# The order of the 64x64 head products in a chunked RWKV recurrence

### Which function is being tuned?

```python
def rwkv7_recurrence(r, w, k, v, kk, a):
    def step(S, inp):
        r_t, w_t, k_t, v_t, kk_t, a_t = inp
        sa = jnp.einsum('bhvk,bhk->bhv', S, -kk_t)
        S = (S * w_t[:, :, None, :] + sa[..., None] * (kk_t * a_t)[:, :, None, :]
             + v_t[..., None] * k_t[:, :, None, :])
        return S, jnp.einsum('bhvk,bhk->bhv', S, r_t)
...
def peer_ffn(c, w_q, sub_keys, u_tab, v_tab):
...
    def block(args):
        xb, ib, gb = args
        u = jnp.take(u_tab, ib, axis=0)
        coef = gb * jax.nn.gelu(jnp.einsum('cd,ced->ce', xb, u), approximate=False)
        return jnp.einsum('ce,ced->cd', coef, jnp.take(v_tab, ib, axis=0))
```

### What does the change do?

From the third tile on (`q` of 4 or more) `squares` takes the four even heads first and then the four odd ones. Every call of `squares` is concerned, 15 sets of eight products in a chunk; operands, results, waits and the other products of the recurrence stay.

```diff
                 def squares(out, a, b):
-                    for i in range(PAIRS):
-                        for e in range(2):
-                            r = rows2[e]
-                            last = pe.matmul(pi[r, out, i * CH:(i + 1) * CH], a[r, i, :], b[r, i, :] if len(b.shape) == 3 else b[r, :],
-                                             start=True, stop=True)
+                    pairs = [(i, e) for i in range(PAIRS) for e in range(2)] if q < 4 else [(i, e) for e in range(2) for i in range(PAIRS)]
+                    for i, e in pairs:
+                        r = rows2[e]
+                        last = pe.matmul(pi[r, out, i * CH:(i + 1) * CH], a[r, i, :], b[r, i, :] if len(b.shape) == 3 else b[r, :],
+                                         start=True, stop=True)
                     return last
```

### What did one profiled run look like?

One profiled execution on the slowest core, in us unless ns is written; L12 is line 12 of the kernel. 1 busy time (PEld: TensorE's weight loads), 2 busy tenths in 40 slices (PEclk: granted clock), 3 DMA queues, 4 the chain that ended last, 5 costly groups with the idle time before them and its releaser, 6 DMA issues.

```text
span 3338.4 us, 42518 instructions
## 1 busy us (share of the span) xinstructions
PE 2725.0 (82%) x15770; PEld 1246.5 (37%) x15770; DVE 2381.1 (71%) x6118; ACT 535.1 (16%) x1170; POOL 1965.2 (59%) x2093
## 2 busy tenths in 40 slices
PE   9998985997999789997867787677767777777887
PEld 7877864333324233333323233233323231222112
DVE  5669888986688756886689777987798756666201
ACT  3222222110121101211011101010111101111101
POOL 1014344665666566666677667766777666667664
PEclk9998996998999899998877887787878787798899
DMA  6549998999999999999999999999999999999997
GB/s 216 186 170 315 325 357 305 385 407 386 393 372 395 396 356 407 400 407 391 409 409 408 405 394 409 409 407 396 399 409 408 406 402 409 405 396 409 409 356 314
DMA packets 385774, 1246.75 MB, mean 373 GB/s; under 512 B 40672, under 2 KB 75616, under 8 KB 384800
## 3 DMA queue, kind: packets, MB, share of 16 engines
q0 software_dynamic: 294912, 1073.87, 82.2%
q1 hardware_dynamic: 90656, 170.17, 14.2%
HBM read 1217.01 MB, written 26.87 MB: 373 GB/s over the span
## 4 chain that ended last, share of the span: by engine, by line
DMA 25%; PE 16%; POOL 9%; DVE 8%; issue 4%; ACT 0%; SPq 0%; POOLq 0%; ACTq 0%; DVEq 0%
DMA e_u<-in_u_tab,e_idx 11%; PE e_acc L1400 5%; DMA e_late<-in_u_tab,e_idx 5%; DMA e_v<-in_v_tab,e_idxT 4%; POOL e_v L1029 3%; PE e_pd L1323 3%; DMA e_late<-in_v_tab,e_idxT 3%; POOL e_u L1021 3%; DVE e_u L2335 3%; PE e_pd L1236 2%; PE e_pl L1488 2%; POOL e_late L1029 1%; POOL e_late L1021 1%; DMA e_side<-h_after_experts 1%; DVE e_late L2335 1%
## 5 line engine op out<-in xcount | busy, mean ns | idle before, releaser
L2335 DVE CUSTOM_DVE_ANT_0 e_u<-e_u,e_c 128x1024 f32<-128x1024 f32 x776 | 942.9, 1216 | 403.8 <-DMA e_u<-in_u_tab,e_idx 384.0
L1021 POOL DMA_INDIRECT e_u<-in_u_tab,e_idx x776 | 746.1, 962 | 691.6 <-DVE e_dots L2335 327.6
L1400 PE MATMUL e_acc<-e_v,e_wd 128*32 128x512 f32 x2792 | 824.6, 691 | 248.4 <-DMA e_v<-in_v_tab,e_idxT 233.6
L1029 POOL DMA_INDIRECT e_v<-in_v_tab,e_idxT x711 | 674.5, 949 | 323.1 <-issue 163.4
L2335 DVE CUSTOM_DVE_ANT_0 e_late<-e_late,e_c 128x1024 f32<-128x1024 f32 x248 | 301.1, 1215 | 138.5 <-DMA e_late<-in_u_tab,e_idx 136.2
L1488 PE MATMUL e_pl<-e_late,e_v 128*128 128x512 f32 x608 | 334.0, 646 | 37.6 <-DMA e_v<-in_w_in 14.2
L1400 PEld LDWEIGHTS e_acc<-e_v,e_wd 128*32 128x32 f32 x2792 | 110.3, 115 | 658.2 <-DMA e_v<-in_v_tab,e_idxT 449.0
L1021 POOL DMA_INDIRECT e_late<-in_u_tab,e_idx x248 | 238.3, 961 | 191.3 <-DVE e_dots L2335 150.1
L1400 PE MATMUL e_acc<-e_late,e_wd 128*32 128x512 f32 x796 | 261.5, 721 | 103.6 <-DMA e_late<-in_v_tab,e_idxT 97.0
L2055 DVE SCALAR_TENSOR_TENSOR e_gbc<-e_hc,e_cw,e_gbc 128x128 f32<-128x128 f32 x960 | 302.0, 341 | 0.4
L1029 POOL DMA_INDIRECT e_late<-in_v_tab,e_idxT x208 | 197.9, 951 | 87.6 <-issue 53.8
(11 more groups left out here) (334 smaller groups left out, 3232.6 us busy)
## 6 DMA issues: line engine op xcount, KB each, us to landing
e_u<-in_w_in SPq DMA_DIRECT2D x38, 512.0 KB, 3.9
e_v<-in_w_in SPq DMA_DIRECT2D x38, 512.0 KB, 6.9
e_v<-in_w_in SPq DMA_DIRECT2D x76, 256.0 KB
e_u<-in_u_tab,e_idx POOLq DMA_INDIRECT x776
e_zb<-in_w_c SPq DMA_DIRECT2D x48, 256.0 KB, 11.7
e_v<-in_v_tab,e_idxT POOLq DMA_INDIRECT x711
e_arena<-in_w_r SPq DMA_DIRECT2D x32, 256.0 KB, 20.9
e_zb<-in_w_r SPq DMA_DIRECT2D x32, 256.0 KB, 8.1
```

Of the source, the lines that this page charges most:

```text
L1021: pool.indirect_dma_start(out=rows_in[i], out_offset=None, in_=io["u_tab"], in_offset=bass.IndirectOffsetOnAxis(ap=idx[n % 2][:, j:j + 1], ...
L1029: pool.indirect_dma_start(out=rows_in[i], out_offset=None, in_=io["v_tab"], in_offset=bass.IndirectOffsetOnAxis(ap=idxT[n % (LAG + 1)][:, ...
L1400: last = pe.matmul(acc[rows, cols], w[:, at_:at_ + 32], rows_in[row][:, cols], start=(step == 0), stop=True, skip_group_check=True)
L2335: dve.tensor_tensor_reduce(rows_in[i], rows_in[i], c[:, :], 1.0, 0.0, ALU.mult, ALU.add, dots[n % 2][:, j:j + 1]).then_inc(s_dot, 1)
```

### What were the times without the change?

| what | before |
|---|---|
| median of three runs | 3343.41 us (3340.93 to 3347.28) |
| the profiled execution | 3340.26 us |
| its span | 3338.4 us |
| TensorE matmul busy | 2725.0 us (82%) |
| VectorE busy | 2381.1 us (71%) |
| GpSimd busy | 1965.2 us (59%) |
| moved by DMA | 1246.75 MB, mean 373 GB/s |
| products of line 1056 on TensorE | 3584 + 256 records, 145.1 + 10.1 us busy |

### Faster or slower?

Change in run time: +0.53%.

The changed kernel took 3358.37 us (3356.13 to 3364.44) against 3340.93 us of the kernel before, timed beside it: a ratio of 1.0053 with a 95% interval of 1.004 to 1.0066, 17.4 us more. The profiled execution of after is the longest of its five (3364.44 us), so the two traces stand 24.0 us apart (3362.4 against 3338.4), not 17.

The account below looks back on a forecast made before the run. The prediction took TensorE, with DMA full too, to bound the third to fifth tile; 18 to 20 us there plus 2 us or less in the last three tiles gave about 20 us more, 3363 us, in the range 3342 to 3392.

Parts of the forecast that it names:

- Products of an even and an odd head overlap in the old order: In the 64x64 products of before: 34 ns a record, against about 52 ns for one half alone, so the heads must overlap.
- In the new order an overlap is left only at the change from even to odd: In the recurrence's sets of 16 records: 0.54 us becomes 0.85 to 1.05, about 0.45 us more; 13.5 us a tile.
- The rate of one half alone: In the new order's 64x64 products: estimated at 52 to 68 ns a record.
- The old time: A set of 16 records in the order of before was put at 0.54 us.
- the 0.45: In the recurrence: the estimated extra time of a set of 16 records in the new order, about 0.45 us.
- In the three full tiles half of the extra time shows: Third to fifth tile, beside the late projection: half of 40 us shows, 18 to 20 us; rows in flight absorb a part.
- In the last three tiles 2 us or less shows: Last three tiles, TensorE busy 28.27 of 40 us beside a full DMA: 2 us or less shows.
- the predicted sum of 20 us: Whole kernel: 18 to 20 us from the full tiles and 2 us or less from the last three, giving 3363 us.

### Why the prediction came out as it did

The main cause: with the four even heads first and then the four odd ones, the products of the two halves of TensorE's array overlap less, a tile's recurrence takes 6.7 us more of TensorE (18.29 became 24.99 us in the fourth tile's, 20.00 became 26.69 in the sixth's), and in the third to fifth tile, where the late projection fills TensorE, nearly all of that goes into the time: 6.0, 8.3 and 5.7 us longer, 20.0 together in the traces, 17.4 us in the medians (3340.93 to 3358.37). With the new order in the last three tiles alone the time stayed (3343.08 against 3343.17 us), and with three quarters of the late projection left out the two orders gave the same stretches to 0.1 us, though the products' busy time grew by 41.9 us, 20.5 of it in these stretches.

- *Products of an even and an odd head overlap in the old order.* This held: in the alternating order records start two at a time, every 57 ns, and in the new one 14 of 23 steps start only one. The Trainium skill, TensorEngine Tiling (Array Packing), Key Properties, says: "Different tiles can execute LdWeights and Matmul in parallel". The trace agrees, with 34 ns a record where both halves are in use and a start every 57 ns where one goes alone.
- *In the new order an overlap is left only at the change from even to odd, so a set takes about 0.45 us more, 13.5 us a tile, 81 us in all.* The direction held, the size was twice too large: 0.27 us for a single set (0.62 to 0.89), 0.39 us for two in a row (1.08 to 1.47), 6.7 to 7.7 us a tile, 42 us over six tiles. The rate of one half alone, put at 52 to 68 ns a record, is borne out (57 ns). The overlap at a change of half was counted as almost nothing; it spans about three records. The old time was too low for single sets as well, 0.54 us where 0.62 is measured, and the 0.45 lay above the middle of its own bounds (0.31 to 0.51 us). With the heads taken two by two, 32 records took 1.13 us (1.08 before, 1.47 in the change) and the kernel 3344.77 us, so of the runs of one, two and four products on one half only the longest cost time that can be measured.
- *In the three full tiles half of the extra time shows, as rows in flight absorb the rest and the DMA engines are full too.* This missed, and in the other direction: of 20.1 us of TensorE time in these tiles 17.4 us showed in the medians (13.4 to 22.1 by the interval), 20.0 us between the traces of before and after, or 16.4 us against the run that has the old order in these tiles. A full DMA was no sign that the added time would be hidden. Two limits lay close together, and the longer sets put TensorE in front: its lines 1488, 1400 and 1056 held 30.7% of the chain of waits from 1300 to 1620 us before and 52.0% after. In 40 us at the end of the fifth tile's recurrence it was busy 38.95 us before and 39.94 after, and the DMA engines fell from 0.98 to 0.90. The room behind such a stretch (TensorE busy 23.28 of 40 us) gave little back: from the products of line 1222, behind the recurrence, to the next tile the three stretches became 0.4, 2.9 and 0.3 us shorter. The DMA engines are at 1.03 there; that they could not bring the next rows any sooner is the likely reason and was not tested.
- *In the last three tiles 2 us or less shows.* This held: 0.0, -0.1 and 0.0 us, for 6.7, 7.7 and 7.3 us more of these products on TensorE. There TensorE is busy about 265 of 355 us, and its slack takes the longer sets.

So the predicted sum of 20 us came near the measured 17 by luck: two steps were off by about a factor of two in opposite directions, 42 us of extra work where 81 were put, and nearly all of it shown in the full tiles where half was put.

### What carries over to other kernels?

Products that use different halves of the array should be issued in turn, or at most in short runs: two 64x64 products in a row on one half cost next to nothing here (1.13 against 1.08 us for 32 records), four in a row a third more (1.47 us). What such a loss is worth is read stretch by stretch: 6.7 us a tile cost nearly all of itself where TensorE was full, and 6.7 to 7.7 us cost nothing where it was busy three quarters of the time. And here a full DMA beside a full TensorE did not hide added TensorE work: of 20.1 us added there 17.4 showed, while 230 us of the late projection's products taken out gave back only 16 us, with TensorE at a lower granted clock and waiting longer for its gathers.

### What was not expected of the hardware?

The overlap at a change of half: the pair of grouped sets needs 23 steps of 57 ns, not 32 or close to it, and with runs of two products only about 17 against 16 in strict alternation. How long the overlap can be was not measured by itself; three records is what the counts of this kernel give, for single sets (13 steps for 16 records) as for pairs.
